# Attention of a two-layer decoder step: the prompt's output projection inside the last two cache steps, and the norm's factor behind the query and key projections

### Which function is being tuned?

```python
def rms_norm(x, g):
    y = xf * lax.rsqrt(jnp.mean(xf * xf, axis=-1, keepdims=True) + EPS)
    return (y * g)
...
def shared_kv(x, pos, norm_g, w_kv, k_g):
    kv = rms_norm(x, norm_g) @ w_kv
    ...
    return partial_rope(rms_norm(k, k_g), pos), v
...
def moba_mixer(x, pos0, k_all, v_all, norm_g, w_q, q_g, w_o):
    q = (rms_norm(x, norm_g) @ w_q).reshape(bsz, t_len, N_HEADS, HEAD_DIM)
    q = partial_rope(rms_norm(q, q_g), pos0 + jnp.arange(t_len, dtype=jnp.int32))
    o = moba_attend(q, pos0, k_all, v_all)
    return o.reshape(bsz, t_len, N_HEADS * HEAD_DIM) @ w_o
...
    xp = xp + moba_mixer(xp, 0, k_p, v_p, *b_args)       # 256 prompt tokens
    xs = xs + moba_mixer(xs, past, k_all_s, v_all_s, *b_args)  # 8 samples, paged cache
    xp = xp + hier_moe(xp, *m_args)
    xs = xs + hier_moe(xs, *m_args)
```

### What does the change do?

It has two parts. The prompt's heads 0 to 7 are all done in steps 5 and 6, four to a step, interleaved, with two buffers each for scores, maxima and sums. The output projection of the 256 prompt tokens (`attention_out`, with its additions, squares and router products) is done in steps 7 and 8, four output blocks to a step; `w_o` is loaded ahead of the last values, in slots 4 and 5. After step 8 the eight samples are projected by themselves, with rows as output and the contraction split over four column groups, and their rows are turned back and added. The second part: `hq` and `hk` hold the input times the gain alone, and the norm's factor, now one number for each token, is applied to the results of the projections. The code after the first MoE stands in both of its bodies. The diff, cut:

```diff
-PROMPT_HEADS = [(), (), (), (), (), (0, 1), (2, 3), (4, 5), (6, 7)]
+PROMPT_HEADS = [(), (), (), (), (), (0, 1, 2, 3), (4, 5, 6, 7), (), ()]
+WO_STEPS = (7, 8)
...
-        W_O = (1, 0)
+        W_O = (4, 5)
-        V_SLOT = [(0, 4), (6, 0), (6, 0), (4, 0), (7, 3), (1, 5), (3, 2), (4, 5)]
+        V_SLOT = [(0, 4), (6, 0), (6, 0), (4, 0), (7, 3), (1, 5), (3, 2), (1, 0)]
```

SyncE, start of an expert layer:

```diff
                 else:
                     sp.wait_ge(pv_out, NS)
-                load(0, DOWN0[layer], down, FT)
-                if layer == 1:
-                    sp.wait_ge(wo_out, KT)
-                load(1, GATE_ODD[layer], gate, KT)
+                    load(1, GATE_ODD[layer], gate, KT)
+                    sp.wait_ge(part_out, 4)
+                    load(0, DOWN0[layer], down, FT)
```

SyncE, cache loads:

```diff
-                    (s_made, 26, load_v, 7, 0), (pv_out, 6, load_v, 7, 1),
-                    (pv_out, 6, load_w_o, 0, 0), (s_made, 28, load_w_o, 0, 1)):
+                    (s_made, 26, load_w_o, 0, 0), (pv_out, 6, load_w_o, 0, 1),
+                    (pv_out, 6, load_v, 7, 0), (s_made, 28, load_v, 7, 1)):
```

ScalarE:

```diff
+                    if n == 1:
+                        nc.scalar.activation(hq[:, k, :], xT[:, k, :], ACT.Copy, scale=gains[:, G_B, k:k + 1])\
+                            .then_inc(hq_made, 1)
...
+                def square_prompt(j):
+                    act.wait_ge(wo_added, j + 1)
+                    nc.scalar.activation(sqM[:, j, 0:NP_TOK], xT[:, j, 0:NP_TOK], ACT.Square).then_inc(sq_made, 1)
+                    nc.scalar.activation(hT[:, j, 0:NP_TOK], xT[:, j, 0:NP_TOK], ACT.Copy, scale=gains[:, G_M + 1, j:j + 1])\
+                        .then_inc(hx_made, 1)
```

TensorE, start of the attention, and the projection of one output block:

```diff
+                sample_part(0, hq, 0, (PB[4], PB[5]))
+                turn_sums()
+                sample_part(1, hk, KT, (PB[2], PB[3]))
...
+                def attention_out(j):
+                    if j == 0:
+                        pe.wait_ge(po_kept, H)
+                    if j >= 2:
+                        pe.wait_ge(wo_added, j - 1)
+                    for h in range(H):
+                        if j == 0 and h % 4 == 0:
+                            arrived(pe, "w_o", W_O[h // 4])
+                        last = mm(PB[j % 2][:, 0:NP_TOK], slot(W_O[h // 4], 4)[:, h % 4, j * P:(j + 1) * P], aT[:, h, 0:NP_TOK],
+                                  start=(h == 0), stop=(h == H - 1))
+                    last.then_inc(wo_out, 1)
+                    if j:
+                        sum_and_route(1, sqM, j - 1)
```

TensorE, in step s, between the step's own sums and values:

```diff
+                    if s in WO_STEPS:
+                        attention_out(4 * (s - WO_STEPS[0]))
                     pe.wait_ge(pm_made, s)
...
+                    if s in WO_STEPS:
+                        attention_out(4 * (s - WO_STEPS[0]) + 1)
                     pe.wait_ge(dg_made, s)
...
+                    if s in WO_STEPS:
+                        attention_out(4 * (s - WO_STEPS[0]) + 2)
                     pe.wait_ge(rs_made, s)
...
+                    if s == NS:
+                        attention_out(KT - 1)
...
+                    if s == WO_STEPS[0]:
+                        attention_out(3)
+                    if s == NS:
+                        sum_and_route(1, sqM, KT - 1)
+                        pe.wait_ge(hx_made, HX + 2 * KT)
+                        turn_tile(0)
```

TensorE, behind the last step:

```diff
-            for j in range(KT):
-                if j >= 2:
-                    pe.wait_ge(wo_added, j - 1)
-                for h in range(H):
-                    ...
-                    last = mm(PB[j % 2][:, 0:T], slot(W_O[h // 4], 4)[:, h % 4, j * P:(j + 1) * P], aT[:, h, :],
-                              start=(h == 0), stop=(h == H - 1))
-                last.then_inc(wo_out, 1)
-                if j >= 2:
-                    sum_and_route(1, sqM, j - 2)
-                    turn_h(1, j - 2)
...
+                pe.wait_ge(wo_added, KT)
+                turn_tile(1)
+                pe.wait_ge(lgT_made, 3)
+                turn_logits(0)
+                turn_logits(1)
+                pe.wait_ge(att_made, NS + 1)
+                for half in range(2):
+                    for h in range(H):
+                        c = h % 4
+                        last = mm(PB[4 + half][32 * c:32 * c + 32, :], aT[:, h, T - 32:T],
+                                  slot(W_O[h // 4], 4)[:, c, 512 * half:512 * (half + 1)],
+                                  start=(h < 4), stop=(h >= 4), tile_position=(0, 32 * c))
+                last.then_inc(part_out, 1)
+                pe.wait_ge(part_kept, 8)
+                for j in range(KT):
+                    last = mm(PB[1][:, 256 + NS * j:256 + NS * (j + 1)], parts[2][:, j // 4, (j % 4) * P:(j % 4 + 1) * P],
+                              const("sum4"), start=True, stop=True)
+                last.then_inc(wo_out, 1)
```

Then come the samples' router products and the turn of their rows. VectorE:

```diff
+                for k in range(KT):
+                    dve.wait_ge(moe_done, k + 1)
+                    v.tensor_scalar(hk[:, k, :], xT[:, k, :], gains[:, G_KV, k:k + 1], None, ALU.mult).then_inc(h_made, 1)
+                dve.wait_ge(ss_out, 2)
+                v.tensor_copy(lgT[0:32, :], PB[2][0:32, 0:T]).then_inc(lgT_made, 1)
+                dve.wait_ge(rms_made, 2)
+                v.reciprocal(rstd_tok[:, :], rms_tok[:, :]).then_inc(rstd_made, 1)
...
-                prompt_after = {1: (prompt_max, 0), 5: (prompt_norm, 0), 10: (prompt_max, 1), 13: (prompt_norm, 1)}
+                    prompt_after = {1: (prompt_max, 0), 3: (prompt_max, 1), 5: (prompt_norm, 0), 6: (prompt_max, 2),
+                                    8: (prompt_norm, 1), 9: (prompt_max, 3), 11: (prompt_norm, 2), 13: (prompt_norm, 3)}
+                    out_after = {7: {2: 0, 5: 1, 10: 2}, 8: {2: 4, 5: 5, 12: 6, 15: 7}}.get(s, {})
```

More of the change, by code:

```diff
@@ L254, in program @@
         aT = region(2112, H, T)
-        s3 = region(0, 3 * P)
-        p3 = region(384, 3 * P)
+        s3, p3 = ([region(off, 3 * P) for off in two] for two in ((0, 1152), (384, 1536)))
         pT3 = region(768, 3 * P)
@@ L810, in square_unit @@
[L810 to L821, removed]
@@ L1104, in turn_y, with moe @@
                     last.then_inc(y_turned, 1)
-            def moe(l):
+            def moe(l, then):
                 def weights_of(i, odd, nth):
@@ L1251, in moe @@
                         turn_y(KT - 1)
+                    then()
                 with pe.Else():
@@ L1309, in moe @@
                             turn_y(k)
-                pe.nop()
-            moe(0)
-            def sample_part(m, h, h_base, banks):
-                for half in range(2):
-                    arrived(pe, f"w_{m}", W_QKV[m][half])
-                    for k in range(KT):
-                        c = k % 4
-                        if half == 0:
-                            pe.wait_ge(h_made, h_base + k + 1)
-                        last = mm(banks[half][32 * c:32 * c + 32, :], h[:, k, T - 32:T], slot(W_QKV[m][half], KT)[:, k, :],
-                                  start=(k < 4), stop=(k >= 4), tile_position=(0, 32 * c))
-                last.then_inc(part_out, 1)
@@ L1351, in _ @@
-            first_half, second_half = range(0, 4), range(4, 8)
-            def turn(u):
-                pe.wait_ge(unit_made, u + 1)
-                if u:
-                    pe.wait_ge(kq_kept, u)
-                for h in range(4):
-                    last = tr(PB[2][:, h * P:(h + 1) * P], rw[:, u % 2, h * HD:(h + 1) * HD], ident)
-                last.then_inc(turn_out, 1)
-            def queries(s, half):
-                mm(PB[6 + half][:, :], bc(ident[0:NS, s:s + 1], [NS, P]), q_s[0:NS, 512 * half:512 * (half + 1)],
-                   start=True, stop=True).then_inc(qb_out, 1)
@@ L1367, in _ @@
-            sample_part(0, hq, 0, (PB[4], PB[5]))
-            sample_part(1, hk, KT, (PB[2], PB[3]))
-            sample_sum(0, (PB[4], PB[5]))
-            sample_sum(1, (PB[2], PB[3]))
-            project(0, range(KT))
-            pe.wait_ge(samp_made, 1)
-            queries(0, 0)
-            queries(0, 1)
-            project(1, range(KT))
-            turn(0)
-            pe.wait_ge(own_in, 1)
-            mm(PB[5][:, 0:H * NS], ones[0:NS, :], ownx[0:NS, :, :].rearrange("p h s -> p (h s)"), start=True, stop=True)\
-                .then_inc(own_out, 1)
@@ L1397, in prompt_turn @@
-            def prompt_turn(h):
-                pe.wait_ge(ps_norm, 2 * (h + 1))
-                if h:
-                    pe.wait_ge(pT_made, h)
-                for b in range(3):
-                    last = tr(PB[1][:, b * P:(b + 1) * P], p3[:, b * P:(b + 1) * P], ident)
-                last.then_inc(pT_out, 1)
-            def prompt_values(h):
-                pe.wait_ge(pT_made, h + 1)
-                if h:
-                    pe.wait_ge(po_kept, h)
-                mm(PB[2][:, 0:2 * P], vrows[:, 0, h * HD:(h + 1) * HD], pT3[:, 0:2 * P], start=True, stop=False)
-                mm(PB[2][:, P:2 * P], vrows[:, 1, h * HD:(h + 1) * HD], pT3[:, 2 * P:3 * P], start=False, stop=True)\
-                    .then_inc(po_out, 1)
```

(119 more changed lines are left out.)

876 lines of the change are left out of this document (470 added, 406 removed).

### What does the profiler show before the change?

One profiled execution on the slowest core, in us unless ns is written; L12 is line 12 of the kernel. 1 busy time (PEld: TensorE's weight loads), 2 busy tenths in 40 slices (PEclk: granted clock), 3 DMA queues, 4 the chain that ended last, 5 costly groups with the idle time before them and its releaser, 6 DMA issues.

```text
span 1009.2 us, 12482 instructions
## 1 busy us (share of the span) xinstructions
PE 925.3 (92%) x4255; PEld 505.0 (50%) x4255; DVE 372.9 (37%) x1799; ACT 159.9 (16%) x402; POOL 40.8 (4%) x61
## 2 busy tenths in 40 slices
PE   6999999999999989987999989775999999989997
PEld 5888888763444433433344333333674444444333
DVE  2143541022222222214597756788112221222113
ACT  2102001022000000002323220223313000000001
POOL 3000110000000000000000000000000000000000
PEclk9999999999999999999999998766899999999999
DMA  9912648029999999999679999998817989999992
GB/s 360 383 57 93 209 146 332 1 112 412 391 393 419 423 423 421 419 412 392 242 255 342 403 335 400 411 410 350 347 41 277 418 319 422 425 421 418 421 417 77
DMA packets 62783, 326.75 MB, mean 324 GB/s; under 512 B 6188, under 2 KB 6412, under 8 KB 51832
## 3 DMA queue, kind: packets, MB, share of 16 engines
q1 hardware_dynamic: 57392, 312.56, 77.3%
q0 software_dynamic: 4432, 11.10, 3.5%
q10 hardware_dynamic: 896, 2.30, 0.6%
HBM read 323.10 MB, written 6.52 MB: 327 GB/s over the span
## 4 chain that ended last, share of the span: by engine, by line
PE 72%; DMA 13%; DVE 9%; SPq 3%; issue 2%; ACT 2%; ACTq 0%; DVEq 0%; POOLq 0%
PE bank L1202 16%; PE bank L1027 12%; DMA ring<-in_moe_w_gate 10%; PE bank L1234 8%; PE bank L1347 7%; PE bank L1081 6%; PE bank L1178 4%; DVE ring L1808 4%; PE bank L1498 3%; SPq L465 3%; PE bank L1462 2%; DMA h_rows<-arena 2%; PE bank L1364 2%; PE bank L1022 1%; PE bank L1323 1%
## 5 line engine op out<-in xcount | busy, mean ns | idle before, releaser
L1202 PE MATMUL bank<-ring,arena 128*64 128x512 f32 x1024 | 230.8, 604 | 17.0 <-DMA ring<-in_moe_w_gate 14.0
L1202 PEld LDWEIGHTS bank<-ring,arena 128*64 128x64 f32 x1024 | 76.7, 139 | 161.0 <-issue 159.6
L1027 PE MATMUL bank<-arena,ring 128*128 128x264 f32 x512 | 120.4, 393 | 0.1
L1234 PE MATMUL bank<-ring,arena 128*64 128x512 f32 x512 | 113.4, 595 | 2.0 <-ACT arena L761 2.0
L1808 DVE CUSTOM_DVE_ANT_0 ring<-ring,bank 128x128 f32<-128x128 f32 x512 | 110.8, 280 | 8.4 <-PE bank L1364 7.0
L1027 PEld LDWEIGHTS bank<-arena,ring 128*128 128x128 f32 x512 | 96.8, 192 | 16.4
L1712 DVE TENSOR_TENSOR xT<-xT,bank 128x264 f32<-128x264 f32 x128 | 54.2, 428 | 123.2 <-PE bank L1178 122.1
L1347 PE MATMUL bank<-ring,arena 128*128 128x512 f32 x192 | 93.1, 635 | 1.2 <-ACT arena L880 1.2
L1234 PEld LDWEIGHTS bank<-ring,arena 128*64 128x64 f32 x512 | 36.2, 137 | 67.6 <-issue 65.2
L1178 PE MATMUL bank<-arena 128*128 128x264 f32 x256 | 67.1, 399 | 1.8 <-ACT arena L766 1.7
L1347 PEld LDWEIGHTS bank<-ring,arena 128*128 128x128 f32 x192 | 37.2, 202 | 52.5 <-issue 49.5
(11 more groups left out here) (255 smaller groups left out, 787.8 us busy)
## 6 DMA issues: line engine op xcount, KB each, us to landing
ring<-in_moe_w_gate SPq DMA_DIRECT2D x32, 2048.0 KB, 21.2
ring<-in_moe_w_up SPq DMA_DIRECT2D x28, 2048.0 KB, 18.1
ring<-in_moe_w_down SPq DMA_DIRECT2D x28, 2048.0 KB, 16.4
ring<-in_cache_k SPq DMA_DIRECT2D x64, 512.0 KB, 9.1
ring<-in_cache_v SPq DMA_DIRECT2D x64, 512.0 KB, 7.6
ring<-in_a_w_in SPq DMA_DIRECT2D x7, 2048.0 KB, 34.4
ring<-in_a_w_out SPq DMA_DIRECT2D x4, 2048.0 KB, 7.9
ring<-in_moe_w_up SPq DMA_DIRECT2D x8, 1024.0 KB, 9.6
```

What stands on the lines that cost most here:

```text
L1027: return mm(bank[:, 0:T], slot(base + k // 2, 2)[:, k % 2, j * P:(j + 1) * P], hT[:, k, :], start=(k == 0), stop=(k == KT - 1))
L1202: last = mm(bank[64 * e:64 * e + 64, :], hg[:, int(odd), k, CAP * e:CAP * (e + 1)], slot(base + e, KT)[:, k, :], start=(k == 0), stop=(k = ...
L1234: last = mm(PB[4 + half][64 * e:64 * e + 64, :], heT[:, f, CAP * e:CAP * (e + 1)], slot(down[0] + e, FT)[:, f, 512 * half:512 * (half + 1) ...
```

### What were the times without the change?

| | |
|---|---|
| time, median of 3 (us) | 1011.35 (1011.09 to 1015.1) |
| profiled execution, its time (us) | 1010.94 |
| its span in the profile (us) | 1009.2 |
| mean granted TensorE clock | 0.955 |
| TensorE busy | 925.3 us (92%) |
| VectorE busy | 372.9 us (37%) |
| ScalarE busy | 159.9 us (16%) |
| HBM read and written | 327 GB/s over the span |

### What happened to the run time?

The edit saved 1.2% of the run time.

The changed kernel takes 999.92 us (median of 3, 998.49 to 1003.86) where the kernel before takes 1011.35 us. The ratio is 0.9875, with a 95% interval of 0.9839 to 0.9912: 11.4 us, or 1.2%, faster. In a later set of runs it took 999.92 us again, beside 1010.67 us. The profiled execution took 998.49 us, with a span of 996.6 us and a mean granted clock of 0.96.

The account below looks back on a forecast made before the run. VectorE was taken to set the cache-walking steps, with DMA engines full, and TensorE alone the chain behind step 8. 23 + 5 - 11 = 17 us off, plus some 2 us from a raised clock, gave 992 us, range 982 to 1003 us.

Parts of the forecast that it names:

- What goes behind step 8: Behind the last cache step: of TensorE's 38.5 us alone, 15 us stay for the samples, so 23 us go.
- the samples' projection: Behind step 8: 16 products, priced at 4.7 us because 32 of that shape took 9.48 us.
- The experts keep their length: Experts behind the router: length unchanged, because their first weights are still fetched while the router runs.
- The front: Ahead of step 1: the samples' projection starts on unnormed data about a microsecond after the last square, 5 us sooner.
- What is given back: Steps 5 to 8: 3 us more each in 5 and 6, 2 us less in 7, some 7 us more in 8; 11 us.
- The clock: Cache steps with moved work: denser TensorE work should raise its granted clock, giving some 2 us more.
- The way to the other side: Steps 7 and 8: clock stays 0.66, additions stall VectorE's key scoring; 35 us longer, kernel 1017 us; chance of slower 0.03.

### Why the range held and half of its terms did not

**The main cause of the gain is the prompt's output projection, moved into the last two cache steps.** With that part of the change alone (the prompt's heads moved up to make room for it, norm and code placement as before) the kernel took 1001.1 us, against 1011.5 us for the kernel before on the same chip and 999.9 us for the whole change. In the trace of the changed kernel 30.9 us are gone between step 8 and the first expert product (53.6 to 22.7 us), and 24.0 us came back in steps 5 to 8 (84.4 to 108.4 us).

The prediction said 992 us, in a range of 982 to 1003 us, and faster. The time was 999.9 us. Direction and range held; the gain was 11.4 us where 19 us were forecast. That the time lies in the range is in part luck: 13 us more were given back than forecast and the 2 us from the clock didn't come, while 4.9 us more than forecast went behind step 8, 1.2 us more at the front, and 3.0 us, of which the forecast had nothing, in the router.

- **What goes behind step 8: right, undersized.** The prediction took the 38.5 us of TensorE's work there and left 15 us for the samples and a turn, so 23 us off. In the trace 10.6 us stayed (734.4 to 745.0 us), so 27.9 us went. One of the mis-sized terms is the samples' projection: it was priced at 4.7 us, from products of the kernel before that ran at a low clock (0.54 in the 5 us of the first line here), and took 3.6 us at full clock. Another 3.0 us came from the router, which took 15.1 us before and 12.2 us after; in it 6 products took 7.56 us before (second line; two records to a product), at a granted clock of 0.79, and 5.99 us after (third line), at 1.00. That makes 30.9 us.

```profile
477.00:482.00 5.00, 5.00 (x28) 1.28 (x24) 3.00 (x8) 0.00 (x0) 0.00 (x0) 0.54 1.03 408
...
761.69 7.56 PE bank L1135 x12
...
749.14 5.99 PE bank L1210 x12
```

- **The experts keep their length because their first weights are fetched while the router runs: right.** The queues stood at 0.01 busy for 12 us behind step 8 before; now they are 0.99 busy from the end of step 8 to the first expert product, and the second MoE kept its length within 1.5 us.
- **The front: 5 us forecast, 6.2 us in the trace, for the wrong reason.** The prediction read the 6.9 us between last square and first product as square, root, reciprocal and product, as the chain of waits named them. But putting the norm back while leaving the code in both bodies of the first MoE gave 4.28 us, and putting the code behind the point where the bodies meet while leaving the norm away gave 6.84 us, the same as before; with both as before it was 6.87 us, and with neither 1.12 us. So the later of two waits was TensorE's own 5.7 us on the way to the common code, and the norm's chain, 2.6 us shorter, was hidden beside it. Moving that code alone, on the kernel before, brought 3.5 us (1008.05 us against 1011.54 us). The prediction put that part of the change at nothing. Without it the norm's part brought no earlier first product, as the 6.84 us show. "Instruction fetch mechanics" of the Trainium skill's page "Runtime: NRT & Kernel Launch" says that a taken branch whose target isn't in the window that the sequencer holds forces a fetch of code before execution goes on. The runs agree in kind with 5.66 us at that place, while the DMA engines were 1.04 busy; that it is a fetch of code is the page's word, as the trace names no releaser.
- **What is given back: the step that failed.** The prediction counted 11 us and measured against it stand 24.0 us. For steps 5 and 6 it took VectorE's 1.5 us for each of two more heads, 6 us for both steps; it was 12.7 us. Step 7 was to become 2 us shorter and became 5.9 us longer. Only step 8 was about right, with 5.4 us for 7 us. A run without heads 4 to 7 brought step 6 from 29.9 to 18.7 us; with two heads it had taken 22.5 us, so the third and fourth head cost 3.7 us each, two and a half times what VectorE's work says. With the clock held at 1.00 by products that nobody reads (next point) steps 5 and 6 stood 4.8 us above the kernel before, within the 6 us, and step 8 5.2 us. Step 7 still stood 2.2 us above it, with TensorE busy for 23.5 of 24.0 us: half of the moved 33 us didn't fit into its idle time (6.9 us before) and the two heads' place, so the step had to be priced by TensorE at any clock.
- **The clock: forecast to rise, it rose in steps 7 and 8 and fell in steps 5 and 6.** The prediction gave 2 us for a clock raised by denser work. With the projection in them, steps 7 and 8 went from 0.65 and 0.70 to 0.85 and 1.00. With four heads each, steps 5 and 6 went from 0.77 and 0.66 to 0.70 and 0.61, although TensorE's share of busy time rose (0.67 to 0.76 in step 5). Why it fell isn't shown: TensorE's idle time in step 5 didn't grow (7.4 us before, 6.7 us after) and its pieces got shorter. The lines are its largest wait there, before and then after (us in total, times, longest us):

```profile
PE bank L1403 <- ACT arena L866: 3.5, 1, 3.5
...
PE bank L1472 <- DVE arena L2019: 3.1, 2, 1.9
```

What the low clock costs is shown. With 60 products that nobody reads put into the waits of steps 5 and 6 the clock was 1.00 in steps 5 to 8, those steps took 96.7 us instead of 108.4 us, and the kernel 985.7 us, 14 us below the changed one. So with the clock held 12 us were given back, close to the prediction's 11 us; these 12 us are counted from the kernel before, whose own clock was 0.65 to 0.77 in those steps. "HAM oscillation — how this bites in real kernels" of the Trainium skill's page "TensorE: Matmul & The Clock Gate" says that gaps in which TensorE waits bring it back to its low clock, and that the work behind a gap pays for it. The runs agree in that filling the waits brought the clock of step 6 from 0.61 to 1.00; they don't show that longer gaps give the lower clock, as step 5's were longer before the change, at 0.77.
- **The way to the other side, partly seen.** The prediction named a clock that stays low in steps 7 and 8 and a VectorE queue held up by the additions, 35 us in all. VectorE did wait 6.0 us for an output block in step 7, at a clock of 0.85, but TensorE was busy 27.2 of 27.7 us, so it set that step; with the clock at 1.00 that step took 24.0 us. Step 8 ran at 1.00.

What stays open is how much of the 11.4 us came from the front (the norm's factor and the code in both bodies). The norm's part is 3.3 us in the trace of the front, and the medians with and without it are 1000.6 and 999.9 us, closer than their spread. The parts don't add up either: the projection alone was 10.5 us faster than the kernel before and the code's place alone 3.5 us, while the whole change was 11.4 us; in the traces the projection's balance is 6.9 us (30.9 less 24.0) and the front's 6.2 us. And the changed kernel with nothing but its code moved behind the meeting point took 1010.5 us, 9 us more than with the norm's factor put back as well (1001.1 us); its ten executions fell into two groups, four of them at 1000.1 to 1002.9 us. The ranges of the medians are wide enough for 1 us and for 6 us at the front. The second MoE took 239.5 us after and 238.0 us before, which wasn't followed up.

### What carries over to other kernels?

Work moved from a stage where TensorE runs alone into one where it waits has to be priced by the engine that sets the receiving stage and at TensorE's granted clock there; a stage in which TensorE waits and its clock is low can be cured or harmed by products that nobody reads, so try them in that very kernel (14 us faster in one here, with 24.0 of 29.9 us busy at 0.61, and 7 us slower in the other, with 15.9 of 22.5 us busy at 0.66). Where two bodies of a branch meet, measure the time from an engine's last instruction ahead of the meeting point to its first behind it, for a chain of waits that names a semaphore there may hide that the engine couldn't have begun earlier, and put the critical engine's code into both bodies.

### What did the runs show that was not expected?

- The gap at the meeting point of two bodies is the same, 5.7 us, in the kernel before and in the changed one with the meeting point put back, where its inputs were ready. The view of waits of the kernel before puts it down to the other chain, for the whole time:

```profile
PE bank L1323 <- DVE arena L1549: 5.7, 1, 5.7
```

- Sixty products added to a kernel took 14 us off it. Their line in the filled kernel's groups (two records to a product) shows that they weren't free of charge, with 15.4 us of TensorE:

```profile
L1523 PE MATMUL bank<-consts 128*128 128x128 f32 x120 | 15.4, 277 | 0.0
```

- A gap costs more than itself. With the meeting point put back, the 16 products behind it took 5.97 us instead of 3.57 us, and with the norm kept and a gap of 3.1 us the 32 of both projections took over 9 us instead of 7.14 us.
- The executions of one kernel can spread by more than the whole change, and the mean granted clock goes with it: with the meeting point put back, from 1000.1 us (0.967) to 1014.3 us (0.954).
